# First weights of three stages held in place a stage earlier through shared buffers, padded queries made a stage earlier, and another order of two loads

**Profiler page.** How to read it: one execution, slowest core, us unless ns; L and a number is a source line. 1 busy time by engine, 2 the same in 40 slices (tenths; PEclk the granted TensorE clock), 3 DMA queues, 4 the chain that set the end, 5 groups by cost and what they waited for, 6 DMA issues and landing times. The chain is left out here.

```text
span 2987.5 us, 40687 instructions
## 1 busy us (share of the span) xinstructions
PE 2680.9 (90%) x16221; PEld 2207.5 (74%) x16221; DVE 1443.1 (48%) x3441; ACT 356.8 (12%) x1030; POOL 672.5 (23%) x679
## 2 busy tenths in 40 slices
PE   7968898659989999998999979797989999999996
PEld 4546346324638899998999957454689999899996
DVE  2322002002125996997555420222499879945553
ACT  2311002001102111210000010012111121100000
POOL 0133400000000342444333200000023334433330
PEclk8788999779999999999999999899999999999998
DMA  4675994999490798998999988468339989899995
GB/s 136 222 254 182 266 349 149 399 356 326 165 368 30 282 377 305 340 358 304 409 409 409 362 288 309 157 253 323 143 142 368 370 297 352 334 354 409 409 409 178
DMA packets 249625, 885.12 MB, mean 296 GB/s; under 512 B 31628, under 2 KB 38956, under 8 KB 238705
## 3 DMA queue, kind: packets, MB, share of 16 engines
q1 hardware_dynamic: 165358, 591.12, 53.8%
q0 software_dynamic: 84080, 291.41, 25.9%
HBM read 863.08 MB, written 109.08 MB: 325 GB/s over the span
## 5 line engine op out<-in xcount | busy, mean ns | idle before, releaser
L2581 PE MATMUL ps<-xT,p1e_uT 128*128 128x192 f32 x2048 | 346.6, 329 | 15.1 <-issue 7.6
L2581 PE MATMUL ps<-xT,p0e_uT 128*128 128x192 f32 x2048 | 346.5, 329 | 11.2 <-DMA p0e_uT<-in_peer_uT 6.4
L2581 PEld LDWEIGHTS ps<-xT,p1e_uT 128*128 128x128 f32 x2048 | 335.6, 192 | 16.9 <-DMA p1e_uT<-in_peer_uT 8.7
L2581 PEld LDWEIGHTS ps<-xT,p0e_uT 128*128 128x128 f32 x2048 | 335.3, 192 | 13.4 <-DMA p0e_uT<-in_peer_uT 8.1
L2607 PE MATMUL ps<-p1e_S,p_qT 128*128 128x192 f32 x2048 | 336.7, 327 | 5.7 <-DMA p_qT<-in_peer_v 5.7
L2607 PE MATMUL ps<-p0e_S,p_qT 128*128 128x192 f32 x2048 | 337.1, 327 | 4.8 <-DMA p_qT<-in_peer_v 4.7
L2607 PEld LDWEIGHTS ps<-p1e_S,p_qT 128*128 128x128 f32 x2048 | 332.7, 190 | 9.6 <-DMA p_qT<-in_peer_v 9.6
L2607 PEld LDWEIGHTS ps<-p0e_S,p_qT 128*128 128x128 f32 x2048 | 332.4, 190 | 9.1 <-DMA p_qT<-in_peer_v 8.9
L2275 POOL DMA_INDIRECT p0e_rows<-in_peer_u,p0e_expert x128 | 153.1, 1196 | 380.5 <-DVE p0e_dots L2374 209.3
L2275 POOL DMA_INDIRECT p1e_rows<-in_peer_u,p1e_expert x128 | 151.6, 1184 | 382.5 <-DVE p1e_dots L2374 212.3
L2385 DVE SCALAR_TENSOR_TENSOR h_tok<-p0e_rows,p0e_dots,h_tok 128x1024 f32<-128x1024 f32 x127 | 163.2, 1285 | 143.7 <-DMA p0e_rows<-in_peer_v,p0e_expert 115.9
(11 more groups left out here) (483 smaller groups left out, 3173.5 us busy)
## 6 DMA issues: line engine op xcount, KB each, us to landing
p_qT<-in_peer_v SPq DMA_DIRECT2D x256, 512.0 KB
p0e_uT<-in_peer_uT SPq DMA_DIRECT2D x128, 512.0 KB
p1e_uT<-in_peer_uT SPq DMA_DIRECT2D x128, 512.0 KB
out_swa_sample<-in_cache_swa_w SPq DMA_DIRECT2D x32, 2040.0 KB, 20.6
e_arena<-in_swa_kT SPq DMA_DIRECT2D x16, 1024.0 KB, 9.1
e_arena<-in_swa_v SPq DMA_DIRECT2D x16, 1024.0 KB, 15.4
out_swa_sample<-in_cache_swa_w SPq DMA_DIRECT2D x8, 2016.0 KB, 26.7
e_arena<-in_attn_w_in SPq DMA_DIRECT2D x6, 2048.0 KB, 36.7
```

Of the source, the lines that this page charges most:

```text
L2581: mm = pe.matmul(k.ps[:, SB[i % len(SB)], 0:TD], ur[:, i % NU, c, :], k.xT[:, c, D0:T], start=(c == 0), stop=(c == KC - 1))
```

**Starting point.**

| | before |
| --- | --- |
| median of 3 runs | 2993.58 us (2991.95 to 2994.78) |
| profiled execution: its time | 2989.28 us |
| its span | 2987.5 us |
| TensorE (PE) busy | 2680.9 us, 90% |
| VectorE (DVE) busy | 1443.1 us, 48% |
| GpSimd (POOL) busy | 672.5 us, 23% |
| ScalarE (ACT) busy | 356.8 us, 12% |
| DMA, mean rate | 296 GB/s, 885.12 MB |
| mean granted clock of TensorE | 0.946 |

**Task.**

```python
def trunk(x, ...):
    for layer in range(DEPTH):                       # DEPTH = 2
        if layer % 2 == 0:
            h, rows, new_bufs = even_mixer(x, pos, ...)    # x @ w_in, latent | window attention, concat @ w_out
        else:
            h, new_st = odd_mixer(x, st, conv_w_in, conv_w, conv_w_out)
        x = layer_norm(DEEPNORM_ALPHA * x + h, ...)
        x = layer_norm(DEEPNORM_ALPHA * x + mem_attend(x, mem_kv[layer], mem_wq[layer], mem_wo[layer]), ...)
        x = layer_norm(DEEPNORM_ALPHA * x + peer(x, peer_wq[layer], peer_subkeys[layer], peer_u[layer], peer_v[layer]), ...)

def peer(x, wq, subkeys, u, v):
    # q = x @ wq; product-key scores; top 16 of 16384 experts for each of 8 heads
    act = gelu(einsum('td,thkd->thk', t, u[experts]))
    return einsum('thk,thkd->td', g * act, v[experts])

def mem_kv_proj(mem, wk, wv):      # keys and values of the prompt's memory, also an output
    k = (mem @ wk); v = (mem @ wv)
```

**Change tried.** Five things are changed, with the buffers that they need.

1. The latent pages, the weight ring of `win`, the sample keys of the window attention and the weight ring of `nx0` share one buffer, `e_ring` (4 slots of 4096 elements in each partition, at the other side of SBUF). SP loads the first 2 MB chunk of `win` at the end of `mla_sample`, into slot 3, once the parts of seven of the eight sequences have been used (`v_used` 28); `win` counts its slots from 3 on.
2. SP issues the first two chunks of `nx0` (`in_attn_w_out`) at the end of the block `sws`. In `attend_packed` a wait for all score steps (`k_used`) now stands ahead of such loads, those of `in_mem_wo` in `m0s` and `m1s` too.
3. The expert stages' `p0e_uT` and `p0e_rows` become parts of one buffer, `front`, which the memory of layer 1 shares. At the end of `peer(0)` SP loads the first chunk of `in_mem_wk` and the memory's rows into it, and `nf0` takes both from there.
4. The padded queries are made by GpSimd in the prompt's attention block before (`swp`, `m0p`, `m1p`), all into `h_tok`. The wait of TensorE's scores for them is gone.
5. In the expert stage the last two `u` tiles (126 and 127) are both loaded ahead of `v` tile 4.

```diff
@@ gemm_stage
-            return ring[:, s, 0:kc * chunk].rearrange("p (c n) -> p c n", c=kc)
+            return ring[:, (s + first_slot) % slots, 0:kc * chunk].rearrange("p (c n) -> p c n", c=kc)
...
-                            pe.wait_ge(ahead[1], 16)
+                            pe.wait_ge(ahead[1], ahead[2])
@@ joined_stage
-        first = 2 if ring.ahead else 0
+        first = 1 if head is not None else 2 if ring.ahead else 0
...
-            if memT is not None:
+            if memT is not None and head is None:
                 sp.dma_start(memT[:, :, :], k.io["mem_T"]).then_inc(mem_landed, 16)
-            if first:
+            if first and out_job:
                 load_norm()
@@ new class
+class PackedQueries:
+    def gpsimd(self, pool):
+        zeroed = self.k.queries_zeroed
+        self.k.n_zeroed += 1
+        pool.memset(self.tile, 0.0).then_inc(zeroed, 1)
+        pool.wait_ge(zeroed, self.k.n_zeroed)
+        for u in range(DEC_B):
+            b = u % PACK
+            pool.tensor_copy(self.tile[:, u, :, DEC_S * b:DEC_S * (b + 1)],
+                             self.qT[:, :, SEQ + DEC_S * u:SEQ + DEC_S * (u + 1)])
@@ attend_packed
-            if a.get("ahead"):
-                a["ahead"](sp)
-
-        @block.gpsimd
-        def _(pool):
-            pool.memset(a["queries"], 0.0).then_inc(staged, 1)
-            pool.wait_ge(staged, 1)
-            for u in range(DEC_B):
-                a["stage"](pool, u).then_inc(staged, 1)
+            sp.wait_ge(k_used, NPART * DEC_B)
+            a["ahead"](sp)
...
-                pe.wait_ge(staged, u + 2)
@@ even_mixer
+            e["ring"] = k.sb(rooms, "e_ring", [P, 4 * KC * 512], side="right")
...
+            begun = Ring(k, c1, "nx0", 4, e["ring"][:, :].rearrange("p (a n) -> p a n", a=4), first_slot=1)
+            swa_sample(k, e, queries, kT, room, lambda sp: begun.load_ahead(sp, out_job))
@@ LatentPages, mla_sample
+    def load_projection(self, sp):
+        first = Q_LORA + KV_LORA + ROPE
+        sp.dma_start(self.e["ring"][:, 3 * KC * 512:].rearrange("p (c n) -> p c n", c=KC),
+                     self.k.io["attn_w_in"][0][:, first + 3 * GW:first + 3 * GW + 512].rearrange("(c p) n -> p c n", p=P)
+                     ).then_inc(self.k.first_landed, 16)
...
+            sp.wait_ge(v_used, 4 * (DEC_B - 1))
+            latent.load_projection(sp)
@@ peer
             for i in range(STEPS - LAST_SPREAD):
                 load_u(LAST_SPREAD + i)
+            for i in range(STEPS - LAST_SPREAD):
                 load_v(NV + i)
             for i in range(NV + STEPS - LAST_SPREAD, STEPS):
                 load_v(i)
+            if next_keys is not None:
+                sp.wait_ge(dotted, STEPS)
+                sp.dma_start(uf[:, 0:KC * 512].rearrange("p (c n) -> p c n", c=KC),
+                             next_keys[:, 0:512].rearrange("(c p) n -> p c n", p=P)).then_inc(k.w_ahead[0], 16)
+                sp.wait_ge(rows_used, 2 * HK)
+                sp.dma_start(gf[:, 0:KC * N_MEM].rearrange("p (c n) -> p c n", c=KC), io["mem_T"]).then_inc(k.w_ahead[1], 16)
+                k.n_ahead += 16
```

More of the change, by code:

```diff
@@ L209, in _, with gemm_stage @@
                                ACT.Copy).then_inc(bank_free, 1)
-def gemm_stage(k, name, jobs, beside=None, copies=(), slots=2, ahead=None, room=None):
+def gemm_stage(k, name, jobs, beside=None, copies=(), slots=2, ahead=None, room=None, first_slot=0):
     nc = k.nc
@@ L349, in load_ahead, with joined_stage @@
             self.load(sp, n, job, 0).then_inc(self.k.w_ahead[n], 16)
-def joined_stage(k, name, ring, out_job, norm, mid=(), last=(), turn_at=0, memT=None, copies=()):
+def joined_stage(k, name, ring, out_job, norm, mid=(), last=(), turn_at=0, memT=None, copies=(), head=None):
     nc = k.nc
@@ L384, in parts, with view @@
             return list(range(chunk // P))
-        first = 2 if ring.ahead else 0
+        first = 1 if head is not None else 2 if ring.ahead else 0
+        def view(n, kc, chunk):
+            return head if head is not None and n == 0 else ring.view(n, kc, chunk)
         def loads_of_slot(n):
@@ L423, in product @@
                     if n < first:
-                        pe.wait_ge(k.w_ahead[n], ring.ahead)
+                        pe.wait_ge(k.w_ahead[n], k.n_ahead if head is not None else ring.ahead)
                     else:
@@ L469, in _ @@
                 if u == n_out and n_mid and memT is not None:
-                    pe.wait_ge(mem_landed, 16)
+                    if head is not None:
+                        pe.wait_ge(k.w_ahead[1], k.n_ahead)
+                    else:
+                        pe.wait_ge(mem_landed, 16)
                 if u == n_out + n_mid:
@@ L1450, with __init__ @@
 class Stores:
-    def __init__(self, begin, sem, due, ahead=None):
-        self.begin, self.sem, self.due, self.ahead = begin, sem, due, ahead
+    def __init__(self, begin, sem, due, ahead=None, queries=None):
+        self.begin, self.sem, self.due, self.ahead, self.queries = begin, sem, due, ahead, queries
     def sync(self, sp):
@@ L1462, in gpsimd @@
     def gpsimd(self, pool):
-        pass
+        if self.queries:
+            self.queries(pool)
     def tensor(self, pe, u):
@@ L1649, in mla_sample @@
         part_size = 4 * PAGE_ROW
-        slots = [latent.first[:, i] for i in range(4)] + [latent.rest[:, i] for i in range(3)] + [more[:, i] for i in range(2)]
+        slots = latent.parts + [more[:, i] for i in range(2)]
         over = [e["qlatT"][:, :, :, :].rearrange("p c h t -> p (c h t)"), e["qrT"][:, :, :].rearrange("p h t -> p (h t)")]
@@ L1935, in swa_sample, with __init__ @@
         "value_order": [NT] + list(range(NT)), "value_part": lambda kk: 0 if kk == NT or kk < 5 else 1 if kk < 9 else 2,
+        "ahead": ahead,
     })
 class Memory:
-    def __init__(self, k, ctx, layer):
+    def __init__(self, k, ctx, layer, front=None):
         io, n = k.io, f"m{layer}"
         self.layer = layer
-        self.oT = k.sb(ctx, n + "_oT", [P, 8, T])
-        self.qT = k.sb(ctx, n + "_qT", [P, 8, T])
-        self.kv = k.sb(ctx, n + "_mkv", [P, 2, 2 * D])
-        self.T = k.sb(ctx, n + "_memT", [P, KC, N_MEM])
+        sizes = [4 * D, KC * N_MEM, 8 * T, 8 * T]
+        if front is None:
+            front = k.sb(ctx, n + "_front", [P, sum(sizes)])
+        kv, mem, oT, qT = [front[:, sum(sizes[:i]):sum(sizes[:i + 1])] for i in range(4)]
+        self.weights = kv.rearrange("p (c n) -> p c n", c=KC)
+        self.kv = kv.rearrange("p (i n) -> p i n", i=2)
+        self.T = mem.rearrange("p (c n) -> p c n", c=KC)
+        self.oT, self.qT = [x.rearrange("p (a t) -> p a t", a=8) for x in (oT, qT)]
         self.queries = ("feat", k.xT, io["mem_wq"][layer], 512, self.qT[:, :, :].rearrange("p a t -> p (a t)"))
@@ L2691, in decode_step @@
                                         prod[:, :, :].rearrange("p a t -> p (a t)"))],
-                                 turn_at=1, memT=memory.T, copies=(0, 0, 2, 2, 2, 2, 2, 1))
+                                 turn_at=1, memT=memory.T, copies=(0, 0, 2, 2, 2, 2, 2, 1),
+                                 head=memory.weights)
                     odd_mixer(k, prod, cT, ring, conv_out)
```

100 lines of the change are left out of this document (52 added, 48 removed).

**Predicted.** TensorE, busy 2680.9 of 2987.5 us, bounds the kernel by its work plus pauses. Terms 11.8 + 0 + 9.1 + 1.4 + 15.2 + 14.9 − 0.7 = 51.7 us, from 2993.58 to 2941.9 us; range 2932 to 2960.

**Effect.** New time over old: 0.982, so faster.

The changed kernel takes 2939.36 us (median of 8 runs, 2935.53 to 2941.22), the kernel before 2993.57 us beside it; the ratio is 0.982 with a 95% interval of 0.981 to 0.9831, that is 51 to 57 us less. The forecast was 2942 us, its range 2932 to 2960. The profiled execution took 2936.34 us with a span of 2934.5, 53.0 less than before.

What follows compares the result with a forecast made beforehand.

Steps and rivals of the forecast that it cites:

- `win`: First weights of the window projection: gain 11.8 us, from 10.7 earlier start, 1.6 clock and 0.5 lost; bounds 1.6 and 12.3.
- The 0.5 us that chunk 4 was to be late: In `win`, the pair needed at 381.5 would get its weights only at 382.0, so 0.5 us is lost.
- `nx0`: First weights, `in_attn_w_out`, loaded at the end of `sws`: first product 9.1 us earlier; bounds 3.7 and 11.3.
- `nf0`: First weights behind the first expert stage: chunk 1 starts at 1760.5 and not 1775.68, gain 15.2 us; lower bound 3.9.
- what is late next is VectorE's norm: In `nf0`, the norm's third tile ends at 1759.6, its transposition takes 0.9, and chunk 1 starts at 1760.5.
- The order of `u` and `v`: Step 127 of both expert stages: pause and half clock go, 6.5 and 8.4 us, together 14.9; 10.6 if the clock stays low.
- Padded queries in `sws`: TensorE's 3.6 us wait goes, but scores wait for keys instead at DMA share 0.98: gain 0, bounds 0 and 3.6.
- Padded queries in the memory blocks: `m0s` and `m1s`: waits of 6.2 us go, but DMA ends these blocks; 0.7 us each, 1.4 together, bounds 0 and 6.2.
- The sign I had named for it: In the memory blocks, the waits for `in_mem_wo` grow to 4 or 5 us.
- GpSimd beside VectorE: Prompt's attention blocks: POOL's 10.9 us of memsets and copies beside VectorE's softmax cost 0.7 us; rival, all 10.9, chance 0.04.
- the reading of the rule in the prediction: VectorE and GpSimd lock shared ports; a memset reads nothing, which would leave the copies, 4.6 of the 10.9 us.
- The slower rival: Expert stages' 512 steps get less clock without the pauses; at 0.963 the gain is gone, at 0.95 3015 us; chance 0.02.

Runs made afterwards that it cites:

- the late `win`: The changed kernel, but the first chunk of the window projection's weights is loaded at that stage's own beginning, as before: 2952.75 us, ratio 0.9867.
- the second comparison: The changed kernel, but the memory keys' first weight chunk and the memory's rows are loaded at the beginning of the stage behind the first expert stage: 2954.83 us.
- the direct reversal: The changed kernel, but GpSimd makes the padded queries at the start of the sample blocks again and TensorE's scores wait for them: 2934.06 us, ratio 0.9835.
- the two reversals: Padded queries made in the sample blocks again, against the changed kernel (2934.06 us) and against the changed kernel with fewer window value loads (2914.83 against 2909.67 us).
- the pair with fewer loads: The changed kernel with 3 of 13 value tiles loaded for six sequences in `sws`: 2909.67 us; the same with padded queries made in the sample blocks: 2914.83 us.

**Why the prediction was right, and where it was not.**

- `win`: right, 12.4 us against 11.8, of which 10.7 is the earlier start and 1.6 the clock, the two terms as they were set; by the late `win` it is 12.1 to 13.7, up to 1.4 over the upper bound of 12.3. The 0.5 us that chunk 4 was to be late didn't come: the pair with it waits 1.73 us for ScalarE's evacuation, as before, and for no weights.
- `nx0`: right, 9.1 us from the last output of `sws` to the first product (12.00 before, 2.87 after), with a wait of 2.2 us as foreseen. One us of it is lost behind: the first 64 matmuls take 30.63 us, and 29.52 before. I had given this stage no change of clock, and that term was missing. It isn't mere scatter: from its first product to its last projection `nx0` takes 97.2 to 97.6 us in the three kernels without the prefetch, and 98.4 to 98.8 in nine of the eleven with it (97.3 in the other two). The granted clock of its first 8 us is 0.62 to 0.67 in these nine and 0.77 to 0.82 in the other five. So the prefetch is worth some 8 us and not 9.1 in most traces; why the half clock lasts longer behind it stays open.
- `nf0`: the size was right (15.4, and 16.4 by the second comparison, against 15.2), and the step "what is late next is VectorE's norm" holds by 0.6 us alone. TensorE waits 0.86 us for the norm's third tile in the trace, and chunk 1 begins 0.7 us behind it, as foretold. But I had not counted the chain of transpositions and evacuations, which is late almost as long: with the norm out of the way the same pair still waits 0.29 us, and the whole gap is no shorter (4.7 against 4.5 us).
- The order of `u` and `v`: right, 15.2 against 14.9, with pause and half clock, in both comparisons.
- Padded queries in `sws`: 0 was predicted; 0.4 is what they cost by the direct reversal and 1.2 by the table, both within the block's scatter. The reason was right, as far as one trace of each can show: 4.2 us where DMA has air, 0.4 where not.
- Padded queries in the memory blocks: 1.4 was predicted; up to the first products of `nm0` and `nm1` it is 1.3 and 2.4 us by the two reversals and 1.9 + 0.5 = 2.4 by the traces of before and after. The mechanism shows in the first block: its wait for `in_mem_wo` is 1.1 us with the queries late and 2.9 with them early (1.8 and 2.8 in the pair with fewer loads). The sign I had named for it, waits of 4 or 5 us, didn't come, as I had started from the 2.8 us of the kernel before, and in the changed kernel these weights come sooner even with the queries late (58.61 us behind the transpositions and not 59.95); why stays open. In the second block the waits show no such growth. Nor was the gain as safe as the number looks: behind the longer wait `nm0` takes 1.7 us more, so up to the expert stage the early queries gained nothing there against the reversal.
- GpSimd beside VectorE: −0.7 was set and −0.1 came. In `swp` one instruction, the first in-place multiplication, takes 0.54 us instead of 0.42. But the reading of the rule in the prediction was the wrong way round, and "no row shows the two at odds" was true only of rows in which the memset met no such operation. The Trainium skill, page "SBUF — State Buffer", section "🔬 SBUF: two separate sides", describes an exclusive lock on a port pair, taken by VectorE operations in a 2-port mode as well as by those with two SBUF inputs, these latter only against a GpSimd operation that reads SBUF. I applied the latter condition to all and counted the memset as free. This case's runs show the memset as the costly one (up to 1.9 us for a VectorE multiplication that meets it, 0.1 for one that meets the copies), which agrees with the page's first half. In the change the memset is over before the first such multiplication: it ends at 476.99 + 2.66 = 479.65, and the multiplication starts at 480.28.
- The slower rival, less clock in the steps, didn't come: the value parts became shorter by what the pauses were, to 350.5 us in both stages.
- The sum, 51.7 against the profile's 53.0, is nearer than single terms of one trace can be, with stretches that scatter by 1 to 2 us: part of that is luck. What came over the terms in `win`, `sws` and the memory blocks (0.6, 1.2 and 2.0 us) was largely made up for by `nx0` (1.1 less) and by the two expert stages up to their values (2.1 less), on which the sum had no term.

**What to carry to other kernels.**

A weight load issued one stage ahead was worth most of its wait here, 9 to 14 us up to the first product, if the memory can be made to overlap with something already dead; the buffers decide, not the queue. The half clock behind the pause came back in `win` (1.6 us), and in `nx0` 1 us of the gain was lost to it. Before a wait is removed, look at the rate of DMA through that block: where it is full, TensorE's earlier start comes back as a wait for data (2.9 us of start, 0.4 of end). And at the end of a stage small stores should not stand behind the next stage's weights, 3.3 us here.

**What the runs showed of the hardware.**

- GpSimd's memset of 2.66 us stops VectorE's in-place float32 multiplication until 0.21 us after its end, three times out of three; the 0.42 us operation becomes 1.47 to 2.30. An operation of VectorE that reads PSUM and one SBUF tensor isn't stopped (0.56 and 0.54 us).
- After step 127's pause of 4.84 us, TensorE's 16 matmuls took 4.34 us and not 2.70, and without the pause this is gone: by the run with this edit alone, the late loads cost 5.9 and 9.2 us for waits of 4.84 and 5.78, 1.2 and 1.6 times the wait.
- How long the half clock lasts behind a pause goes with the pause in two places, though no run isolates it. From the first product of `nm0` to the expert stage it is 44.3 us behind waits of 0.8 to 1.8 us and 46.0 to 47.3 behind waits of 2.8 to 3.2 (three and eleven traces). From the first product of `nx0` to its last projection it is 97.2 to 97.6 us behind waits of 11.3 us and mostly 98.4 to 98.8 behind those of 2.1 to 2.9, the other way round. For `nm1`, with 44.3 to 47.4 us, the wait alone doesn't tell: 44.3 came behind waits of 0.7, 1.5 and 2.8 us.
- The same `mla_sample` took 133.7 to 140.7 us in different executions, by far the largest scatter in the program. What makes it wasn't looked into.
